# Moving squares, query rotation and normalisation between engines in a one-core hybrid decoder step

### What does this kernel compute?

```python
def _hgrn2_layer(h, s0, norm_g, w_in, lb, gnorm, w_out):
    u = _rmsnorm(h, norm_g) @ w_in
    q, f, i, g = jnp.split(u, [...], axis=-1)
...
    o, s_new = _chunked_gated_recurrence(q, k, v, log_f, s0.astype(F32))
    o = _rmsnorm(o, gnorm).reshape(B, T, HG_VAL_DIM)
    y = (o * jax.nn.silu(g.astype(F32))).astype(h.dtype) @ w_out
    return h + y, s_new.astype(s0.dtype)

def _swa_layer(h, k, v, pos, past_k, past_v, norm_g, w_in, sinks, w_out):
    u = _rmsnorm(h, norm_g) @ w_in
    q, gate = jnp.split(u, [ATT_Q_DIM], axis=-1)
    q = _rope(q.reshape(B, T, ATT_Q_HEADS, ATT_HEAD_DIM), pos)
...
    o = _sink_attention(qb, band(k), band(v), mask, sinks_g)
...
    y = (o * jax.nn.silu(gate.astype(F32))).astype(h.dtype) @ w_out
    return h + y
```

### What does the change do?

- Weights 2 are loaded ahead of the last four token-first tiles instead of behind the masks.
- ScalarE squares all eight tiles (before: four each on ScalarE and VectorE) and rounds weights 2 between the sixth and the seventh.
- In the last iteration of the recurrence ScalarE does the norm scale ahead of the next square, and VectorE applies the last head's norm ahead of the evictions of gate block 4.
- Queries: VectorE evicts with 0.125 times the row scale into KE, GpSimd multiplies KE by the cosines, VectorE shuffles, multiplies by the sines and adds. Before, ScalarE copied the raw queries, the row scale was folded into the two tables once, and VectorE multiplied by both.

```diff
--- before.py
+++ after.py
@@ -327,7 +327,7 @@
     vn_done = sem("vn_done")
     q_raw = sem("q_raw")
     q_shuffled = sem("q_shuffled")
-    cs_done = sem("cs_done")
+    q_cos = sem("q_cos")
     q_sin = sem("q_sin")
     q_rot = sem("q_rot")
     cache_in = sem("cache_in")
@@ -482,10 +482,11 @@
         load_weights(1)
         for c in range(NC):
             sp.dma_start(XT[c][:, 0:D], xt_d[:, c]).then_inc(xt_in[c], 16)
+            if c == 3:
+                load_weights(2)
         sp.dma_start(XS, xs_d).then_inc(xt_in[NC - 1], 16)
         for t, d in ((ident[:], ident_d), (lmask[:].rearrange("p l w -> p (l w)"), lmask_d), (imask[:], imask_d)):
             sp.dma_start(t, d).then_inc(masks_in, 16)
-        load_weights(2)
 
         def states(r):
             if r:
@@ -768,6 +769,9 @@
                 gate_product(NU * j + i)
         for j in range(HP):
             prepare(N_BQ + j + 2)
+            pool.wait_ge(q_raw, j + 1)
+            pool.wait_ge(q_shuffled, j + 1)
+            nc.gpsimd.tensor_tensor(KE[:], KE[:], CS[:, 0], ALU.mult).then_inc(q_cos, 1)
         prepare(N_B2 + 2)
         def cut_slice(q):
 
@@ -911,19 +915,19 @@
             nc.scalar.activation(XH[:, k, :], A[:, k, :], ACT.Copy, scale=gain[:, GAIN_A, k:k + 1]).then_inc(x_hi_act, 1)
         prepare(1)
         act.wait_ge(setup_dve, 1)
-        for c in range(NC // 2):
-            act.wait_ge(xt_in[c], 16)
+        for c in range(NC):
+            act.wait_ge(xt_in[c], 32 if c == NC - 1 else 16)
             nc.scalar.activation(XT[c][:, 0:D], XT[c][:, 0:D], ACT.Square, accum_out=SUM[:, c:c + 1]).then_inc(sq_done, 1)
             if c == 2:
-                act.wait_ge(setup_dve, 2)
+                act.wait_ge(setup_dve, 3)
                 nc.scalar.activation(lbw[:, 1], lbw[:, 1], ACT.Exp).then_inc(lbl_exp, 1)
-        act.wait_ge(xt_in[NC - 1], 32)
+            if c == 5:
+                prepare(2)
         nc.scalar.activation(XS, XS, ACT.Square, accum_out=SUM[0:DEC, NC:NC + 1]).then_inc(sq_done, 1)
         act.wait_ge(sq_done, NC + 1)
         nc.scalar.activation(SUM, SUM, ACT.Ln, scale=1.0 / D, bias=eps[:]).then_inc(sq_done, 1)
         act.wait_ge(sq_done, NC + 2)
         nc.scalar.activation(RSTD, SUM, ACT.Exp, scale=-0.5).then_inc(rstd_done, 1)
-        prepare(2)
         for i in range(2):
             act.wait_ge(spread, i + 1)
             nc.scalar.activation(RB[:, half(i)], R[i][:], ACT.Copy).then_inc(rb_done, 1)
@@ -948,10 +952,10 @@
                     query_gate(it)
                 if slot == 8 and r >= 0:
                     copy_turned(r, "T", KTT[:])
+                if it == HEADS and slot >= 2:
+                    norm_head(slot - 2)
                 if it == HEADS and 1 <= slot < HEADS:
                     square_head(slot - 1)
-                if it == HEADS and slot >= 2:
-                    norm_head(slot - 2)
         prepare(N_G + 5)
         copy_head(HEADS - 1)
         square_head(HEADS - 1)
@@ -1032,14 +1036,8 @@
             for i in range(NU):
                 gate_softplus(N_B1 + j, i)
                 gate_exponential(NU * j + i)
-        act.wait_ge(k_out, 16)
         for j in range(HP):
             prepare(N_BQ + j + 2)
-            for i in range(NU):
-                act.wait_ge(unit_done, NU * (N_BQ + j) + i + 1)
-                if j:
-                    act.wait_ge(q_shuffled, j)
-                nc.scalar.activation(KE[:, seg(i)], G[i][:, 0:TU], ACT.Copy).then_inc(q_raw, 1)
 
         def exponentials(q):
             keys = slice(P if q % NC == 0 else 0, 2 * P)
@@ -1257,14 +1255,9 @@
             dve.wait_ge(x_hi_act, k + 1)
             nc.vector.scalar_tensor_tensor(XL[:, k, :], A[:, k, :], g, XH[:, k, :].bitcast(fp32), ALU.mult, ALU.subtract
                                            ).then_inc(x_lo, 1)
+        nc.vector.memset(AT[:], 0.0).then_inc(setup_dve, 1)
         dve.wait_ge(lbl_in, 16)
         nc.vector.tensor_tensor(lbw[:, 1], lbw[:, 0], lbw[:, 0], ALU.subtract).then_inc(setup_dve, 1)
-        dve.wait_ge(setup_dve, 1)
-        for c in range(NC // 2, NC):
-            dve.wait_ge(xt_in[c], 32 if c == NC - 1 else 16)
-            nc.vector.tensor_tensor_reduce(out=XT[c][:, 0:D], in0=XT[c][:, 0:D], in1=XT[c][:, 0:D], scale=1.0, scalar=0.0,
-                                           op0=ALU.mult, op1=ALU.add, accum_out=SUM[:, c:c + 1]).then_inc(sq_done, 1)
-        nc.vector.memset(AT[:], 0.0).then_inc(setup_dve, 1)
         dve.wait_ge(lbl_exp, 1)
         nc.vector.reciprocal(lbw[:, 2], lbw[:, 1]).then_inc(lb_done, 1)
         dve.wait_ge(lb_done, 1)
@@ -1275,7 +1268,7 @@
         nc.vector.tensor_scalar(lb2[:, :, 1], lb2[:, :, 0], -1.0, 1.0, ALU.mult, ALU.add).then_inc(lb_done, 1)
         dve.wait_ge(rb_done, 3)
         dve.wait_ge(masks_in, 16 * 3)
-        dve.wait_ge(setup_dve, 3)
+        dve.wait_ge(setup_dve, 2)
 
         for it in range(HEADS + 1):
             r = it - 1
@@ -1332,20 +1325,18 @@
         dst = gate_raw(3)
         for i in range(NU):
             evacuate(NU * (N_G + 3) + i, i, dst)
+        apply_norm(HEADS - 1)
         for m in range(4, HEADS):
             dst = gate_raw(m)
             first = 2 * (m - 4)
             evacuate(NU * (N_G + m), 0, dst)
             apply_gate(first)
-            if m == 4:
-                apply_norm(HEADS - 1)
             evacuate(NU * (N_G + m) + 1, 1, dst)
             if m < HEADS - 1:
                 apply_gate(first + 1)
-                cut_output(first)
+            cut_output(first)
             evacuate(NU * (N_G + m) + 2, 2, dst)
             if m == HEADS - 1:
-                cut_output(first)
                 apply_gate(first + 1)
             cut_output(first + 1)
 
@@ -1429,25 +1420,26 @@
                     dve.wait_ge(v_turned, 3)
                     nc.vector.tensor_copy(VN[:], R[2][0:DEC, 0:P]).then_inc(vn_done, 1)
                 gate_minimum(NU * j + i)
-            if j == 0:
-                for c in range(2):
-                    nc.vector.scalar_tensor_tensor(CS[:, c], CS[:, c], 0.125, RB[:], ALU.mult, ALU.mult).then_inc(cs_done, 1)
-
-        dve.wait_ge(cs_done, 2)
+
+        dve.wait_ge(k_out, 16)
+        dve.wait_ge(kb_done, 1)
         for j in range(HP):
+            prepare(N_BQ + j + 2)
             for i in range(NU):
-                if i == 2:
-                    prepare(N_BQ + j + 2)
-                dve.wait_ge(q_raw, NU * j + i + 1)
-                nc.vector.tensor_tensor(A[:, j, seg(i)], G[i][:, 0:TU], CS[:, 0, seg(i)], ALU.mult).then_inc(unit_read, 1)
-            if j:
-                dve.wait_ge(q_rot, j)
+                u = NU * (N_BQ + j) + i
+                dve.wait_ge(unit_done, u + 1)
+                if j:
+                    dve.wait_ge(q_rot, j)
+                nc.vector.scalar_tensor_tensor(KE[:, seg(i)], G[i][:, 0:TU], 0.125, RB[:, seg(i)], ALU.mult, ALU.mult
+                                               ).then_inc(unit_read, 1)
+            dve.wait_ge(unit_read, NU * (N_BQ + j) + 3)
+            nc.vector.tensor_copy(dsm[:, 5:6], KE[:, 0:1]).then_inc(q_raw, 1)
             nc.vector.stream_shuffle(KE2[:], KE[:], SWAP).then_inc(q_shuffled, 1)
             dve.wait_ge(q_shuffled, j + 1)
             nc.vector.tensor_tensor(KE2[:], KE2[:], CS[:, 1], ALU.mult).then_inc(q_sin, 1)
+            dve.wait_ge(q_cos, j + 1)
             dve.wait_ge(q_sin, j + 1)
-            dve.wait_ge(unit_read, NU * (N_BQ + j) + 3)
-            nc.vector.tensor_tensor(A[:, j, :], A[:, j, :], KE2[:], ALU.add).then_inc(q_rot, 1)
+            nc.vector.tensor_tensor(A[:, j, :], KE[:], KE2[:], ALU.add).then_inc(q_rot, 1)
         dve.wait_ge(q_rot, HP)
 
         def minima(q):
```

### What did one profiled run look like?

The page is one execution under the profiler, slowest core; times in us unless marked ns, Lnnn a source line. Parts: engine busy times, 40 slices in busy tenths (PEclk is TensorE's granted clock), DMA queues, the critical chain, the costliest instruction groups (busy, mean ns, idle before and its releaser), DMA issues.

```text
span 1020.2 us, 22053 instructions
## 1 busy us (share of the span) xinstructions
PE 992.0 (97%) x9218; PEld 924.9 (91%) x9218; DVE 568.4 (56%) x1141; ACT 380.6 (37%) x762; POOL 403.4 (40%) x294
## 2 busy tenths in 40 slices
PE   6999999999999999799999999999999999999996
PEld 6989999999999998699999999999998787778895
DVE  5355554646454544546932335366676756966644
ACT  6522313131323223324432233422236757745422
POOL 1364546363545544312235341341115333444333
PEclk9999999999999999899999999999999999999998
DMA  9421231312121213331333324211112223332113
GB/s 364 160 64 69 61 97 33 107 43 87 43 87 44 86 44 95 119 108 45 127 125 126 125 83 143 77 56 42 55 55 70 63 63 105 94 80 76 33 36 132
DMA packets 52915, 89.86 MB, mean 88 GB/s; under 512 B 15720, under 2 KB 34760, under 8 KB 52688
## 3 DMA queue, kind: packets, MB, share of 16 engines
q1 hardware_dynamic: 52816, 88.46, 26.5%
HBM read 70.80 MB, written 17.64 MB: 87 GB/s over the span
## 4 chain that ended last, share of the span: by engine, by line
PE 90%; ACT 3%; DVE 2%; DMA 2%; POOL 1%; issue 1%; SPq 0%; DVEq 0%; ACTq 0%
PE G L1619 59%; PE G L1893 9%; PE R L1673 3%; PE R L1839 3%; PE R L1851 3%; PE R L1866 3%; PE R L1695 1%; PE R L1684 1%; PE R L1647 1%; PE R L1698 1%; PE R L1619 1%; DMA FG<-head_scales 1%; PE R L1704 1%; POOL WR L674 1%; PE R L1659 1%
## 5 line engine op out<-in xcount | busy, mean ns | idle before, releaser
L1619 PE MATMUL G<-XH,WH 128*128 128x344 f32 x1176 | 383.4, 328 | 7.8 <-ACT XH L911 7.8
L1619 PE MATMUL G<-XL,WH 128*128 128x344 f32 x1176 | 376.2, 322 | 3.3 <-DVE EV L1415 1.3
L1619 PEld LDWEIGHTS G<-XH,WH 128*128 128x128 f32 x1176 | 222.3, 190 | 15.9 <-issue 13.9
L1619 PE MATMUL G<-XH,WL 128*128 128x344 f32 x744 | 236.4, 321 | 0.0
L1619 PEld LDWEIGHTS G<-XL,WH 128*128 128x128 f32 x1176 | 221.9, 189 | 7.1 <-issue 4.4
L680 POOL TENSOR_TENSOR WL<-WR,WH 128x1024 fp32r<-128x1024 f32 x40 | 103.4, 2585 | 159.4 <-ACT WH L824 159.4
L1619 PEld LDWEIGHTS G<-XH,WL 128*128 128x128 f32 x744 | 140.7, 190 | 0.0
L1619 PE MATMUL G<-XL,WL 128*128 128x344 f32 x432 | 138.4, 320 | 0.0
L824 ACT ACTIVATE WH<-WR 128x1024 fp32r<-128x1024 f32 x58 | 61.2, 1055 | 188.3 <-PE G L1619 162.1
L711 POOL TENSOR_TENSOR K<-K,FP 128x512 f32<-128x512 f32 x48 | 76.5, 1594 | 106.9 <-PE R L1673 106.9
L757 POOL TENSOR_TENSOR SP<-SP,small 128x1024 f32<-128x1024 f32 (+1 forms) x32 | 57.2, 1787 | 130.3 <-DVE small L1476 130.3
(11 more groups left out here) (258 smaller groups left out, 1694.3 us busy)
## 6 DMA issues: line engine op xcount, KB each, us to landing
WR<-w SPq DMA_DIRECT2D x58, 512.0 KB, 3.6
A<-x SPq DMA_DIRECT2D x8, 516.0 KB, 7.7
FG<-head_scales SPq DMA_DIRECT2D x8, 516.0 KB, 3.6
RESO<-x SPq DMA_DIRECT2D x8, 516.0 KB, 4.8
h_spill<-H SPq DMA_DIRECT2D x8, 516.0 KB, 3.1
gate_spill<-EV SPq DMA_DIRECT2D x24, 172.0 KB, 1.9
RES<-h_spill SPq DMA_DIRECT2D x24, 172.0 KB, 2.5
y<-H SPq DMA_DIRECT2D x24, 172.0 KB, 1.9
```

The lines of the kernel that those rows point to most:

```text
L1619: return nc.tensor.matmul(U[unit_bank(NU * n + i)][:, 0:TU], w[:, n % 3, k, :], x[:, seg(i)], start=(k == 0 and p == 0), stop=(k == KT - 1 ...
```

### What were the times without the change?

| | before |
|---|---|
| median of 3 runs | 1022.9 us (1022.0 to 1023.65) |
| profiled execution, its own time | 1022.0 us |
| its span in the profile | 1020.2 us |
| TensorE matmuls busy | 992.0 us (97%) |
| VectorE busy | 568.4 us (56%) |
| GpSimd busy | 403.4 us (40%) |
| ScalarE busy | 380.6 us (37%) |
| mean granted clock | 0.992 |
| DMA in the first fortieth of the span | 364 GB/s |

### Faster or slower?

The edit cost 1.2% of the run time.

| | before | after |
|---|---|---|
| median, measured side by side | 1023.3 us | 1036.0 us (1032.5 to 1038.3) |
| ratio after to before | | 1.0117, 95% interval 1.0096 to 1.0140 |
| profiled execution: time, span | 1022.0, 1020.2 us | 1032.45, 1030.7 us |
| mean granted clock of that execution | 0.992 | 0.989 |
| TensorE matmuls busy | 992.0 us | 995.3 us |

The account below looks back on a forecast made before the run. TensorE, busy 992.0 of 1020.2 us, was taken as the bound, so only its waits count. Terms 3.0 + 1.8 + 0.9 + 0.9 = 6.6 us, shaded to 6.1, gave 1029.0 us, range 1024.5 to 1033.0.

Parts of the forecast that it names:

- TensorE's waits set the end: Whole kernel: TensorE is busy 992.0 of 1020.2 us, so the end moves only by time added to or taken from its waits.
- Prologue: Start, ahead of the spreading of the scale: later landings and ScalarE alone squaring bring 3.0 us of new waiting.
- The rounding of the weights between the squares: Prologue, on ScalarE: rounding a weight tile between the squares takes 1.06 us, counted towards the later statistics.
- Swap of square and norm: Last head, on ScalarE: moves the 5.29 us wait to an earlier product without shortening it, 0.
- Last norm ahead of the evictions: Last head: the norm, done near 473.1, comes ahead of the eviction freeing a bank TensorE wants near 471.8; 1.8 us.
- First query block: Start of the query blocks: a 1.22 us weight remainder comes ahead of the eviction TensorE already waits for; 0.9 us.
- End of the query blocks: After the last block: GpSimd's 2.40 us product delays the first scores by 0.4 and the next by 0.5; 0.9 us.
- the next scores: After the last query block: scores whose minima stand behind a later weight gain are delayed by 0.5 us.
- Shading 6.6 us down to 6.1: The sum of all terms, 6.6 us, was lowered to 6.1 because some waits may absorb others.

### Why the prediction had the direction and missed the size

The prediction was slower by 6.1 us, to 1029.0, with 1024.5 to 1033.0 as its range. The kernel took 1036.0 us, 12 us more than before by the ratio of 1.0117. The main cause is not one place: new waits of TensorE behind work put ahead of what it waits for, on VectorE, ScalarE and GpSimd, and half clock behind some of them. With the prologue's change alone (loads reordered, all squares on ScalarE) the kernel lost 3.2 us, with the last norm ahead of the evictions and the cut order alone 4.7, with the query blocks alone 4.3; together 12.2, against the whole change's 12.0. Each of these has an interval of some 1.5 us to either side. The largest single item in the profile after is the end of the query blocks: TensorE waits 2.9 us ahead of the first scores and loses 1.5 us more at half clock.

- **TensorE's waits set the end: right.** VectorE lost 3 us of work and ScalarE 5 us, and the kernel became slower all the same.
- **Prologue, forecast 3.0 us for later landings and more squares on ScalarE: right in kind, a little high.** The last tile landed at 29.73 instead of 28.20 us, and one more square of 1.06 us stood behind it on ScalarE; the profile after shows a 2.3 us wait and a shift of 2.5 us, the part alone 3.2 us. The rounding of the weights between the squares, part of the forecast sum, cost nothing: ScalarE had 0.66 us to wait for a landing there. And a square took ScalarE 1.06 us, not the 1.25 of the forecast, which is near VectorE's 1.23 for the squares that it did before.
- **Swap of square and norm, forecast 0: right as far as the runs can tell.** The 5.3 us wait moved to an earlier product, as said. In the profile after this stretch came out 1.3 us shorter than before, but over four kernels with the swap it averaged -0.2 us (from -1.3 to +0.7) and over three without it -0.3.
- **Last norm ahead of the evictions, forecast 1.8 us: right.** TensorE waited 1.72 us, and fell 1.9 us further behind.
- **The order of the last cuts: not in the sum, though in the diff.** The cut of head 6 (VectorE's rounding of the gated output) waits for ScalarE's rounding and now stands ahead of the last eviction of a gate block: VectorE evicts at 511.26 us, and TensorE waits 1.3 us and falls 1.5 us further behind. This step failed: the sum put a change of order at nothing without a reason.
- **Gate blocks of the second layer: a gain that the sum left out.** Before, VectorE scaled the two tables while GpSimd applied a weight gain, which took 2.89 us. After, the same weight gain takes 1.90 us and a 1.29 us wait of TensorE further on is gone, with the query blocks changed alone too. So work taken off VectorE did help in one place.
- **First query block, forecast 0.9 us for a weight remainder ahead of its evictions: the wait grew by 0.8, and half clock behind it cost 1.5 more in this execution.** TensorE waited 1.9 us instead of 1.2. In three other kernels with this wait (1.9, 1.9 and 2.4 us) the clock behind it stayed at 1.00.
- **End of the query blocks, forecast 0.4 us for the first scores and 0.5 for the next ones: the term that was mis-sized most, and the step that failed.** The forecast took GpSimd's product at 2.40 us, as it ran alone, and had VectorE's add run unhindered. They took 3.39 and 2.91 us (the add alone: 1.23), each beside an instruction of the other engine. That is 0.99 + 1.68 = 2.67 us more in a chain that had no room left: with the shorter durations it takes 5.7 us from the last eviction's start, and TensorE has 5.6 us of other work. The wait ahead of the scores was 2.86 us, and half clock behind it cost 1.5; the 0.5 us for the next scores did not come. With the cosine product on VectorE the wait was 0.06 us, the half clock was gone and the kernel took 1030.3 us; with the weight gain out of the add's way the add took 1.23 us and the kernel 1032.1. That the product's 3.39 us comes from VectorE's product beside it is argued from the overlap and not shown: no run moved the one away from the other.
- **Half clock was left out of the sum**, though the profile before showed it (0.86 from 400 to 425 us, behind the 5.3 us wait). In the profile after it cost 1.5 us in the query blocks and 1.5 behind the scores. Shading 6.6 us down to 6.1, as waits might absorb one another, has nothing in the traces for it: each shift lasted until the next. The times cannot tell 0.5 us.

The profile before could have told of the two engines' interference. A weight gain on GpSimd started 0.19 us behind VectorE's sine product and took 2.81 us, against 1.90 elsewhere, and VectorE's add started beside it and took 2.81, against 1.23:

```profile
684.60 1.23 DVE L1447 TENSOR_TENSOR KE<-KE,CS 128x1032 f32<-128x1032 f32 x1
685.87 2.81 DVE L1450 TENSOR_TENSOR A<-A,KE 128x1032 f32<-128x1032 f32 x1
...
684.79 2.81 POOL L674 TENSOR_TENSOR WR<-WR,gain 128x1024 f32<-128x1024 f32 x1 [5.57 <-DMA WR<-w]
```

The Trainium skill's page "SBUF — State Buffer", section "Who interferes with whom", says that a VectorE instruction with two SBUF inputs contends with a GpSimd instruction that reads SBUF, and that the one that issues second is blocked until the first ends. By that rule the add, issued 0.07 us behind a gain of 1.89 us, takes an estimated 1.82 + 1.23 = 3.05 us, and the cosine product, 0.10 us behind a sine product of 1.23, an estimated 1.13 + 2.40 = 3.53. The trace agrees to within 0.14 us: 2.91 and 3.39.

What stays open: the median lies 2.2 us further from before than the profiled execution's span difference of 10.5 us. Executions of the kernel after had spans from 1029.8 us, at a mean granted clock of 0.990, to 1036.5 us at 0.984, so more time at half clock goes with the longer ones; where it fell in those executions no trace shows. It need not be behind a wait: between 820 and 850 us, in the attention, TensorE was busy throughout in every trace, and the granted clock there was 0.89 with the prologue alone, with the query blocks alone and with the weight gain moved, and 0.94 in the other five. The lower one goes with 1.3 to 1.5 us more in that stretch.

### What carries over to other kernels?

When TensorE is 97% busy, price a reordering by the instruction that TensorE waits for: list what now stands ahead of it in its engine's list, each with the wait of its own that it brings along. Price a product on GpSimd or VectorE by what the other engine does in that same microsecond, not by its duration alone. Give a wait a second price for the clock behind it, here 1.5 us, in full for a wait near 3 us and as a chance for one near 2, and go through every hunk of a diff, as waits at different places of one chain of TensorE's work add up. And before a step in one trace is put down to a change, see whether it comes back in the traces of other kernels with the same change: a step of -1.3 us here did not.

### What did the runs show of the hardware?

- A GpSimd product of 128x1032 took 2.40 us alone and 3.39 or 3.40, eight times of eight, beside a VectorE product; a VectorE add took 1.23 us alone and 2.91 beside a GpSimd product of 1.89. With that GpSimd product (the weight gain) moved earlier the same add took 1.23 again, and with VectorE's table scaling taken away a weight gain fell from 2.89 to 1.90 us.
- New waits of TensorE of 2.86, 2.9 and 2.97 us were each followed by half clock; of twelve from 1.7 to 2.4 us in the seven traces one was. A wait of about 3 us was followed by half clock in one execution and a wait of 2.3 us at the same place was not in another: the sixteen small matmuls took 3.32 us against 2.05 before. Behind 1.9 us in the second query block the full change ran at half clock for a while (granted clock 0.72 from 675 to 681 us), while with the query blocks alone the clock there stayed at 1.00 (670 to 690 us).
- From 820 to 850 us TensorE was busy for 30.00 us of 30 and yet its granted clock was 0.94 in five traces, the one before among them, and 0.89 in three.
- The same kernel's executions lay up to 6.7 us apart in span, with the granted clock between 0.984 and 0.992; the kernel before stayed within about 4.6 us.
